# Output transposes two or three steps later and GpSimd products in smaller pieces in an eight-core decoder trunk

## The chip, the cores and the metric

The kernel runs on the 8 cores of one Trainium2 chip. Each core computes one of the 8 sequences of the batch through both layers, with all weights; the cores exchange nothing. The time is device microseconds from one execution's start to its end on the slowest core, and the time of a kernel is the median of several executions.

## The reference, cut to what matters

```python
for l in range(2):
    h = rms_norm(x, attn_norm_g[l])
    proj = h @ w_in[l]            # pool 512 | diff q, k, v 512 each | fox q, k, v 512 each | forget 8 | gates 3 * 1024
    y_pool = pool_mixer(u_pool, pool_w[l], pool_scale[l])     # running means over 2, 4, 8, 16 tokens, minus the token
    # differential attention: 4 heads of two 64-wide halves; q and k are normalized per 64, partly rotated
    a = masked_softmax(s1) - lam * masked_softmax(s2)
    o_diff = rms_norm(a @ dv, diff_subln_g[l]) * (1 - lam_init)
    # forgetting attention: 8 heads of 64, q and k normalized
    s = q @ k.T * scale + (F[:, None] - F[None, :])           # F = cumsum(log_sigmoid(forget logits))
    o_fox = masked_softmax(s) @ fv
    br = [y @ w_branch[l, n] for n, y in enumerate((y_pool, y_diff, y_fox))]
    x = x + sum(sigmoid(gates) * br) @ w_out[l]
    x = x + mixture_of_experts(rms_norm(x, ffn_norm_g[l]))    # top 1 of 4 groups, top 2 of its 4 experts
    x = x + sigmoid(rms_norm(x, ple_norm_g[l]) @ w_ple_gate[l]) * (p[l] @ w_ple[l])
```

A sequence has 2048 tokens of width 1024.

## The kernel before, in words

A layer is a row of stages: norm, attention, branches and output projection, routing and experts, embedding gate. Each engine has its own queue, written out in program order; `sig` objects are semaphores, and `e.wait_ge(*name.at(...))` makes the engine wait.

The attention stage works in 8 units. Units 0 to 3 are the differential heads, one each; units 4 to 7 are pairs of forgetting heads (the softmax units with decay). A unit's scores are cut into steps: 36 in units 0 to 3 (256 queries by 256 keys, both halves), 40 in units 4 to 7 (512 queries by 128 keys, two heads). All 304 steps stand in one list `FLAT`, after a lead-in of 30 steps without scores (the prologue), and `START[u]` is the first step of unit u. In step n TensorE issues the scores of step n+1 (`score_pe`), then the step's jobs, then the product of probabilities and values of step n-1 (`value_pe`); ScalarE takes exp of step n's scores; VectorE and GpSimd do what is due at fixed offsets.

The jobs of a step fill the gaps between scores. They belong to the next unit or to the pooling branch: "P", half of a projection of 128 tokens to q, k and v (`proj_pe`, L697; VectorE copies the bank out in `raw_dve`, L711 to L715); "K", the transposes of a group of 4 normalized q and k tiles (`qk_pe`, L810; copied by VectorE at L815); "U" and "W", the two products of the pooling branch (L602, copied by ScalarE at L622, and L611, copied by ScalarE at L617); "F", the sums of forget logits; and "Y", the transposes of a group of 4 normalized output tiles into yT (`y_pe`, L983; copied by VectorE at L988). P and U are spread evenly by `spread`, K comes 11 steps after its group's last projection, W 6 steps after its U, and Y at the steps that the table `Y_AT` lists by hand. All jobs take the two banks 6 and 7 in turn: `job_bank_free` makes a job wait until the job two before it in this order has been copied out. U's copy is issued by ScalarE two steps after the product, behind that step's exp; W's one step after.

Around the change: `square_act`, `sum_dve` (L732), `rstd_act` and `norm_qk_dve` (L749) normalize a group of 4 raw tiles, and `gain_pool` on GpSimd multiplies them by the gain into `TBQ`, 6 steps after the projection: in units 0 to 3 two products with the rotary tables (L769), one product over the 48 unrotated of 64 channels of all 4 tiles (L771) and two sums (L774, L775); in units 4 to 7 two products over 2 tiles each (L760). `decay_v_pool` multiplies the values of units 4 to 7 by the decays into `VP` (L801), four key tiles per instruction, in four portions q of a unit, ahead of the steps that use them. `out_dve` takes a finished output tile: in units 0 to 3 from a copy in SBUF (L923 to L943), in units 4 to 7 from the banks (L952, L956), and the next tile's first value product (L898) waits for that. `subnorm_pool` (L966, L968) and `subnorm_dve` (L975) finish a differential tile. The output slots `YSB` are two, in turn. The pooling branch's running sums are VectorE's L647 (one per doubling of the window), L658 takes the difference, L637 carries the last 16 columns over.

GpSimd also issues the weight loads of later units (`unit_load`, L674 to L676), of the pooling branch (L593) and the conversion of the expert weights (L680, L681).

Of the kernel before, what the change touches and what calls it, by code (L numbers as in the profile page):

```python
# [12 lines left out]
ALU = mybir.AluOpType  # L13
# [39 lines left out]
def build_program(NL, layer0):  # L53
    table = {"counting": True}
    emit(bass.Bass("TRN2", target_bir_lowering=False), NL, layer0, table)
    table["counting"] = False
    nc = bass.Bass("TRN2", target_bir_lowering=False)
    emit(nc, NL, layer0, table)
    return nc


def emit(nc, NL, layer0, table):
# [38 lines left out]
    with es:  # L101
        es.enter_context(nc.allow_non_contiguous_dma(reason="tiny per-layer parameter vectors"))

        def sb(name, shape, dt):
            return es.enter_context(nc.sbuf_tensor(name, list(shape), dt))
# [49 lines left out]
        qkg = [sb("qkg%d" % i, [128, 256], F32) for i in range(2)]  # L155
# [134 lines left out]
        UNITS = range(8)  # L290
# [6 lines left out]
        START = [flat_no[(u, 0)] for u in UNITS]  # L297
# [51 lines left out]
        U_AT = {n: [(k[1], k[2]) for k in v if k[0] == "U" and k[3]] for n, v in PARTS.items()}  # L349
        K_AT = {n + 11: v for n, v in GROUPS_AT.items() if v}  # L350
        W_AT = {n + 6: v for n, v in U_AT.items() if v}
        Y_AT = {START[u] + i: (u, g) for u in UNITS for i, g in (((10, 0), (17, 1), (28, 2)) if u < 4 else ((8, 0), (17, 1), (29, 2)))}
        Y_AT.update({START[u] + 7: (u - 1, 3) for u in UNITS if u})
        FORGET_STEP = 2
        SPAN = range(-LEAD, STEPS)

# [3 lines left out]
        def step_jobs(n):  # L360
            jobs = [("K", u, g) for u, g in K_AT.get(n, [])]
            if n in Y_AT:
                jobs.append(("Y",) + Y_AT[n])
            if n == FORGET_STEP:
# [336 lines left out]
        def group_before(u, g, n):  # L701
            return (u, g - n) if g >= n else (u - 1, g - n + 4)
# [48 lines left out]
        def gain_pool(e, li, u, g):  # L751
            raw = RAWG[g % 2]
            out = TBQ[g % 2]
            pu, pg = group_before(u, g, 2)
            if pu >= 0:
                e.wait_ge(*k_tp.at(li, pu, pg))
            e.wait_ge(*p_qn.at(li, u, g))
            if u >= 4:
                for t in range(0, 4, 2):
                    ins = e.tensor_tensor(out.rearrange("p (t c) -> p t c", t=4)[:, t:t + 2], raw.rearrange("p (t c) -> p t c", t=4)[:, t:t + 2], qkg[1][:].unsqueeze(1).to_broadcast([128, 2, 256]), ALU.mult)  # L760
                ins.then_inc(*p_qk.up(li, u, g))
                return
            r16 = raw.rearrange("p (h d) -> p h d", d=64)
            o16 = out.rearrange("p (h d) -> p h d", d=64)
            pu, pg = group_before(u, g, 1)
            if pu >= 0:
                e.wait_ge(*p_qk.at(li, pu, pg))
            for m, table in ((MC, CC), (MS, SS)):
                ins = e.tensor_tensor(m.rearrange("p (b h) c -> p b h c", h=2), r16[:, :, 0:16].rearrange("p (b h) c -> p b h c", h=2), table[:, 8 * g:8 * g + 8].unsqueeze(2).to_broadcast([128, 8, 2, 16]), ALU.mult)  # L769
            ins.then_inc(*p_rot.up(li, u, g))  # L770
            e.tensor_tensor(out.rearrange("p (t h d) -> p t h d", t=4, h=4)[:, :, :, 16:64], raw.rearrange("p (t h d) -> p t h d", t=4, h=4)[:, :, :, 16:64],  # L771
                            qkg[0][:].rearrange("p (h d) -> p h d", h=4)[:, :, 16:64].unsqueeze(1).to_broadcast([128, 4, 4, 48]), ALU.mult)
            e.wait_ge(*p_rot.at(li, u, g))
            e.tensor_tensor(o16[:, :, 0:8], MC[:, :, 0:8], MS[:, :, 8:16], ALU.subtract)  # L774
            e.tensor_tensor(o16[:, :, 8:16], MC[:, :, 8:16], MS[:, :, 0:8], ALU.add).then_inc(*p_qk.up(li, u, g))  # L775
# [11 lines left out]
        def decay_v_pool(e, li, u, q):  # L787
            n = 4 * (u - 4) + q - 2
            if n >= 0:
                e.wait_ge(*av_mm.at(li, 4 + n // 4, FLAST[n % 4]))  # L790
            e.wait_ge(*p_raw.at(li, u, 4 * q + 3))
            if u == 4 and q == 0:
                e.wait_ge(*decay_act.at(li))
                e.wait_ge(*ones_pool.at(li, 3))
            if u == 5 and q == 0:
                e.wait_ge(*ones_pool.at(li, 4))
            for T in (2 * q, 2 * q + 1):
                n = 2 * T + 2
                for a in range(0, n, 4):
                    b = min(n, a + 4)  # L800
                    ins = e.tensor_tensor(VP[T % 4][:, a:b], Vf[u % 2][:, a:b], decay[:, u - 4, a:b, :, T].unsqueeze(3).to_broadcast([128, b - a, 2, 65]), ALU.mult)  # L801
            ins.then_inc(*vp_pool.up(li, u, q))

# [268 lines left out]
        def attention_pool(e, li):  # L1072
# [19 lines left out]
            for n in SPAN:  # L1092
                u, i = FLAT[n] if n >= 0 else (-1, -1)
                if i == 1:
                    if u < 7:
                        weights_convert(e, li, u)
                if (u, i) in ((3, 1), (4, 5)):
                    e.wait_ge(*av_mm.at(li, u - 1, nsteps(u - 1) - 1))
                    if u == 4:
                        e.wait_ge(*o_dd.at(li, 3, 7))  # L1100
                    e.memset(Vf[(u + 1) % 2][:, :, :, 64:65], 1.0).then_inc(*ones_pool.up(li, u))
                if tile_end(n - 3) is not None and tile_end(n - 3)[0] < 4:
                    subnorm_pool(e, li, *tile_end(n - 3))
                if u >= 4 and i == 1:
                    decay_v_pool(e, li, u, 1)
                if u >= 4 and i == 6:
                    decay_v_pool(e, li, u, 2)
                if i == 7 and u < 6:
                    unit_load(e, li, u + 2)
                if u >= 4 and i == 14:  # L1110
                    decay_v_pool(e, li, u, 3)
                if (u, i) in ((5, 20), (7, 2)):
                    pooling_load(e, li, 2 if u == 5 else 3)
                if u == 6 and i == 20:
                    weights_convert(e, li, 7)
                for v, g in groups_at(n - 6):
                    gain_pool(e, li, v, g)
                if 3 <= u < 7 and i == 26:
                    decay_v_pool(e, li, u + 1, 0)
# [788 lines left out]
```

## Time and profile before

| | us |
|---|---|
| median of 3 runs | 2768.81 (2762.99 to 2795.5) |
| the profiled execution | 2770.31 |
| its span on the slowest core, 6 | 2768.8 |
| spans of the other cores | 2736.3 to 2753.1 |
| TensorE busy | 2327.6 |
| VectorE busy | 1508.2 |
| ScalarE busy | 1210.3 |
| GpSimd busy | 924.4 |

The profile is of one execution and shows core 6. Its span runs from the first to the last instruction; 1.5 us of the execution lie outside it. PE is TensorE's matmuls and PEld its weight loads, DVE is VectorE, ACT ScalarE, POOL GpSimd. Times of instructions in the rows are in us from the span's start unless marked ns.

### The profile page before, as it was taken

To read this page: it belongs to the slowest core of one execution; us is meant where nothing else is said; L and a number is where in the kernel's file an instruction comes from. 1 tells how busy PE (TensorE), PEld (TensorE's weight loads), DVE (VectorE), ACT (ScalarE), POOL (GpSimd) and SP (SyncE) were. 2 spreads that over 40 slices of the span, in tenths; PEclk is the share of its full clock that TensorE was granted. 3 is DMA by queue.
4 is the path that set the end of the run, shared out by engine and by line. 5 is a ranking of instruction groups with operands and counts; after the bars stand their busy time and mean duration, and the time that the engine had idled before them with its cause. 6 is when DMAs were issued, how large, how long until landed. Compare 5 with 4: busy or idle time off the path is not lost.

```text
span 2768.8 us, 51893 instructions; the slowest of 8 cores (2736.3 to 2768.8 us)
## 1 busy us (share of the span) xinstructions
PE 2327.6 (84%) x17330; PEld 1273.4 (46%) x17507; DVE 1508.2 (54%) x2960; ACT 1210.3 (44%) x1755; POOL 924.4 (33%) x1159
## 2 busy tenths in 40 slices
PE   3788888868899949996778888798789999499978
PEld 3455555544344424454344555455443444244544
DVE  3677665555354563332876667555633547433348
ACT  5466666654112342212665666566532124222235
POOL 5344455541111123222543444555411112232231
PEclk9899999989999969999898999899899999799989
DMA  8555555534634336786643333344246342458854
GB/s 164 63 58 58 59 58 62 62 36 62 116 44 47 49 118 217 210 234 218 184 95 58 59 59 59 58 62 93 17 69 121 39 40 69 141 200 244 261 185 165
DMA packets 209215, 291.71 MB, mean 105 GB/s; under 512 B 154544, under 2 KB 163264, under 8 KB 200256
## 3 DMA queue, kind: packets, MB, share of 16 engines
q0 software_dynamic: 177888, 211.82, 42.8%
q1 hardware_dynamic: 31072, 76.56, 7.9%
q8 instruction: 151, 2.47, 0.4%
q14 instruction: 104, 0.85, 0.1%
HBM read 336.86 MB, written 97.62 MB: 157 GB/s over the span
## 4 chain that ended last, share of the span: by engine, by line
PE 64%; DVE 14%; issue 10%; DMA 6%; ACT 3%; POOL 2%; another core or an unknown queue 1%; DVEq 1%; ACTq 0%; POOLq 0%; SPq 0%
PE PSa L697 11%; PE PSa L1171 10%; PE PSa L1561 5%; PE PSa L1530 5%; PE PSa L1176 5%; PE PSa L1540 5%; PE PSa L891 4%; DMA wsl<-w_branch 3%; PE PSa L844 3%; PE PSa L833 3%; PE PSa L898 2%; PE PSa L1645 2%; PE PSa L1187 2%; DVE PR L647 2%; PE PSa L602 1%
## 5 line engine op out<-in xcount | busy, mean ns | idle before, releaser
L697 PE MATMUL PSa<-wsl,hT 128*128 128x384 bf16 x1792 | 380.0, 340 | 37.2 <-DVE x_sb L713 12.4
L1171 PE MATMUL PSa<-hT,wsl 128*128 128x512 bf16 x1504 | 367.6, 385 | 24.5 <-DMA wsl<-w_branch 20.8
L1203 ACT ACTIVATE TB<-PSa 128x512 bf16<-128x512 f32 x192 | 114.6, 597 | 458.3 <-PE PSa L1171 437.2
L867 ACT ACTIVATE x_sb<-PSa 128x1024 bf16<-128x1024 f32 x224 | 226.8, 1026 | 146.0 <-PE PSa L844 106.3
L860 ACT ACTIVATE x_sb<-PSa 128x1024 bf16<-128x1024 f32 x224 | 226.2, 1024 | 86.9 <-PE PSa L833 85.9
L711 DVE COPY TFa<-PSa 128x256 f32<-128x256 f32 x256 | 107.9, 422 | 257.6 <-PE PSa L697 257.3
L1171 PEld LDWEIGHTS PSa<-hT,wsl 128*128 128x128 bf16 x1536 | 151.1, 99 | 210.4 <-issue 34.8
L697 PEld LDWEIGHTS PSa<-wsl,hT 128*128 128x128 bf16 x1792 | 152.7, 100 | 165.3 <-issue 105.5
L1176 PE MATMUL PSa<-yT,wsl 128*128 128x512 bf16 x752 | 195.2, 379 | 0.8
L801 POOL TENSOR_TENSOR R<-x_sb 128x520 bf16<-128x520 f32 (+1 forms) x160 | 169.3, 1089 | 60.7 <-PE PSa L898 60.7
L1151 POOL DMA_DIRECT2D wsl<-w_in x48 | 42.6, 888 | 429.3 <-PE PSa L1176 410.8
L1588 DVE TENSOR_TENSOR TFa<-TFa,PSa 128x512 f32<-128x512 f32 (+2 forms) x112 | 62.1, 554 | 225.7 <-PE PSa L1540 146.4
L898 PE MATMUL PSa<-R,x_sb 128*128 128x65 bf16 x2176 | 127.1, 200 | 66.1 <-DVE x_sb L956 59.3
L891 PE MATMUL PSa<-x_sb 128*128 128x129 bf16 x2176 | 181.6, 228 | 0.8 <-issue 0.4
L1224 DVE TENSOR_TENSOR TB<-TB,PSa 128x512 bf16<-128x512 bf16 x128 | 88.1, 688 | 166.0 <-PE PSa L1176 156.8
L891 PEld LDWEIGHTS PSa<-x_sb 128*128 128x128 bf16 x2176 | 150.3, 102 | 43.0 <-issue 20.7
L898 PEld LDWEIGHTS PSa<-R,x_sb 128*128 128x128 bf16 x2176 | 111.7, 102 | 105.5 <-issue 74.0
L1561 PE MATMUL PSa<-R,yT 128*128 128x512 bf16 x650 | 145.1, 381 | 11.5 <-DVE yT L1591 5.2
L760 POOL TENSOR_TENSOR x_sb<-TFa,qkg 128x512 bf16<-128x512 f32 x64 | 86.6, 1372 | 196.8 <-DVE TFa L749 196.8
L1573 ACT COPY TFa<-PSa 128x512 f32<-128x512 f32 (+2 forms) x56 | 26.8, 479 | 277.1 <-PE PSa L1536 214.8
L1530 PE MATMUL PSa<-yT,hT 128*128 128x512 bf16 (+2 forms) x756 | 135.0, 320 | 9.5 <-ACT TFa L1576 8.5
L1540 PE MATMUL PSa<-yT,hT 128*128 128x512 bf16 (+2 forms) x768 | 136.5, 322 | 2.1 <-DVE TFa L1588 1.3
(280 smaller groups left out, 4366.2 us busy)
## 6 DMA issues: line engine op xcount, KB each, us to landing
wgu_s<-moe_w_gu POOLq DMA_DIRECT2D x16, 2048.0 KB, 18.8
wsl<-w_in POOLq DMA_DIRECT2D x90, 256.0 KB, 5.4
x_sb<-x SPq DMA_DIRECT2D x8, 2048.0 KB, 12.0
wdn_s<-moe_w_dn POOLq DMA_DIRECT2D x16, 1024.0 KB, 25.1
y_s<-PR SPq DMA_DIRECT2D x28, 512.0 KB
h_s<-yT SPq DMA_DIRECT2D x32, 256.0 KB, 2.5
x_s<-x_sb SPq DMA_DIRECT2D x4, 2048.0 KB, 7.3
x_sb<-x_s SPq DMA_DIRECT2D x4, 2048.0 KB, 10.3
```

What stands on the lines that cost most here:

```text
L697: ins = e.matmul(bk[:, 0:384], hT[:, k, tsl(t)], wv[:, k, 0:384], start=(k == 0), stop=(k == 7))
L801: ins = e.tensor_tensor(VP[T % 4][:, a:b], Vf[u % 2][:, a:b], decay[:, u - 4, a:b, :, T].unsqueeze(3).to_broadcast([128, b - a, 2, 65]), A ...
L860: e.activation(P, PSa[:, b0:b0 + 2, :].rearrange("p b c -> p (b c)"), AF.Exp, scale=0.125).then_inc(*e_act.up(li, u, i))
L867: e.activation(P, PSa[:, b0:b0 + 2, :].rearrange("p b c -> p (b c)"), AF.Exp, scale=0.125).then_inc(*e_act.up(li, u, i))
L891: ins = e.matmul(pb[4 + j][:, a * 129:(a + 1) * 129], P[:, at:at + 128], Vd[u % 2][:, kb, :], start=(kb == 0 and a == 0), stop=(kb == 2 * ...
L898: ins = e.matmul(pb[4 + a][:, j * 65:(j + 1) * 65], P[:, at:at + 128], VP[(2 * T + j // 2) % 4][:, m, a, :], start=(m == 0 and j == 0), st ...
L1171: ins = e.matmul(pb[bg], wv[:, k, :], hT[:, k, qsl(q)], start=(k == 0), stop=(k == 7))
L1176: ins = e.matmul(pb[bb], wv[:, 8 + k, :], yT[:, n * 4 + k, qsl(q)], start=(k == 0), stop=(k == 3))
L1203: e.activation(TB[g % 2][:, 0:512], pb[2 * (g % 2)], AF.Sigmoid).then_inc(*gate_act.up(li, g))
L1530: ins = e.matmul(pb[2 * fc][:, 0:rows], wv[:, k, fc * 128:(fc + 1) * 128], hTs[:, k, 0:rows], start=(k == 0), stop=(k == 7))
L1540: ins = e.matmul(pb[2 * fc + 1][:, 0:rows], wv[:, k, 256 + fc * 128:256 + (fc + 1) * 128], hTs[:, k, 0:rows], start=(k == 0), stop=(k == 7))
L1561: ins = e.matmul(pb[4 + ix % 3], ACT4[:, c, tt * 128:(tt + 1) * 128], WD[c // 2][:, c % 2, cg * 512:(cg + 1) * 512], start=(c == 0), stop= ...
```

## The change

Three edits, nothing else.

The table of output transposes is changed: the transposes of output group 0 of a unit go from step 10 to step 12 in units 0 to 3 and from step 8 to step 11 in units 4 to 7; those of group 3, which run in the next unit, from its step 7 to its step 9. Groups 1 and 2 stay. The order in which jobs take the two banks follows from the table.

GpSimd's scaling of q and k by the gain is issued per tile: in units 4 to 7 four products of 256 columns instead of two of 512, in units 0 to 3 four products of 192 instead of one of 768. The rotary products and sums stay.

The decay products are issued per two key tiles (260 columns) instead of per four (520, with a rest of 260 where the count asks for it).

```diff
-        Y_AT = {START[u] + i: (u, g) for u in UNITS for i, g in (((10, 0), (17, 1), (28, 2)) if u < 4 else ((8, 0), (17, 1), (29, 2)))}
-        Y_AT.update({START[u] + 7: (u - 1, 3) for u in UNITS if u})
+        Y_AT = {START[u] + i: (u, g) for u in UNITS for i, g in (((12, 0), (17, 1), (28, 2)) if u < 4 else ((11, 0), (17, 1), (29, 2)))}
+        Y_AT.update({START[u] + 9: (u - 1, 3) for u in UNITS if u})
...
-                for t in range(0, 4, 2):
-                    ins = e.tensor_tensor(out.rearrange("p (t c) -> p t c", t=4)[:, t:t + 2], raw.rearrange("p (t c) -> p t c", t=4)[:, t:t + 2], qkg[1][:].unsqueeze(1).to_broadcast([128, 2, 256]), ALU.mult)
+                for t in range(4):
+                    ins = e.tensor_tensor(out[:, 256 * t:256 * t + 256], raw[:, 256 * t:256 * t + 256], qkg[1][:], ALU.mult)
...
-            e.tensor_tensor(out.rearrange("p (t h d) -> p t h d", t=4, h=4)[:, :, :, 16:64], raw.rearrange("p (t h d) -> p t h d", t=4, h=4)[:, :, :, 16:64],
-                            qkg[0][:].rearrange("p (h d) -> p h d", h=4)[:, :, 16:64].unsqueeze(1).to_broadcast([128, 4, 4, 48]), ALU.mult)
+            for t in range(4):
+                e.tensor_tensor(out.rearrange("p (t h d) -> p t h d", t=4, h=4)[:, t, :, 16:64], raw.rearrange("p (t h d) -> p t h d", t=4, h=4)[:, t, :, 16:64],
+                                qkg[0][:].rearrange("p (h d) -> p h d", h=4)[:, :, 16:64], ALU.mult)
...
-                for a in range(0, n, 4):
-                    b = min(n, a + 4)
+                for a in range(0, n, 2):
+                    b = a + 2
```

## Rows read from the trace of the kernel before

**Rows 1.** The page, busy time by engine, share of the span, instructions.
```profile
PE 2327.6 (84%) x17330; PEld 1273.4 (46%) x17507; DVE 1508.2 (54%) x2960; ACT 1210.3 (44%) x1755; POOL 924.4 (33%) x1159
```

**Rows 2.** Stretches of layer 0's attention: length, busy us by engine, clock, DMA.
```profile
core 6: us, PE busy (x) PEld busy (x) DVE busy (x) ACT busy (x) POOL busy (x), PEclk, DMA share, GB/s
...
96.00:376.00 280.00, 243.28 (x2501) 154.28 (x2500) 197.66 (x551) 177.67 (x228) 119.08 (x163) 0.92 0.55 60
376.00:658.00 282.00, 225.58 (x2223) 133.94 (x2247) 157.21 (x301) 172.57 (x230) 134.25 (x126) 0.92 0.50 53
```

**Rows 3.** TensorE's waits, 96 to 376 us, then 376 to 640: total, times, longest.
```profile
PE PSa L983 <- DVE x_sb L713: 8.0, 3, 3.2
...
PE PSa L898 <- DVE x_sb L956: 29.6, 8, 9.8
```

**Rows 4.** VectorE's lines with SBUF operands, whole span: count, ns min/median/max, starts.
```profile
L943 DVE SCALAR_TENSOR_TENSOR x_sb<-x_sb x128: 284/291/1641, 103.4 to 1751.6; 128x128 f32<-128x128 f32 x128
...
L975 DVE SCALAR_TENSOR_TENSOR x_sb<-x_sb,sm,subg x128: 335/345/4511, 112.6 to 1754.4; 128x128 bf16<-128x128 f32 x128
...
L658 DVE SCALAR_TENSOR_TENSOR PR<-PR x24: 691/858/3923, 430.0 to 2018.8; 128x512 bf16<-128x512 f32 x24
...
L647 DVE TENSOR_TENSOR PR<-PR x80: 696/706/2982, 405.6 to 2017.9; 128x527 f32<-128x527 f32 x32, 128x526 f32<-128x526 f32 x24, 128x524 f32<-128x524 f32 x16, 128x520 f32<-128x520 f32 x8
```

**Rows 5.** Timeline, unit 1: start, length, in brackets idle time before and its releaser.
```profile
176.66 1.85 POOL L771 TENSOR_TENSOR x_sb<-TFa,qkg 128x768 bf16<-128x768 f32 x1
177.03 1.63 DVE L943 SCALAR_TENSOR_TENSOR x_sb<-x_sb 128x128 f32<-128x128 f32 x1 [0.18 <-DVE x_sb L936]
...
183.73 0.59 PE L983 MATMUL PSa<-ident_b,x_sb 128*128 128x128 bf16 x4 [2.80 <-DVE x_sb L713]
```

**Rows 6.** Timeline, unit 7, around its step 13.
```profile
611.16 4.07 DVE L647 TENSOR_TENSOR PR<-PR 128x527 f32<-128x527 f32 x3
611.39 3.28 POOL L760 TENSOR_TENSOR x_sb<-TFa,qkg 128x512 bf16<-128x512 f32 x2 [13.82 <-DVE TFa L749]
...
615.40 1.30 DVE L658 SCALAR_TENSOR_TENSOR PR<-PR 128x512 bf16<-128x512 f32 x1 [0.17 <-DVE PR L647]
...
618.00 0.60 PE L898 MATMUL PSa<-R,x_sb 128*128 128x65 bf16 x8 [5.14 <-DVE x_sb L956]
```

**Rows 7.** Timeline, unit 7, around its step 5.
```profile
587.92 6.10 DVE L647 TENSOR_TENSOR PR<-PR 128x527 f32<-128x527 f32 x3
...
591.32 6.25 POOL L801 TENSOR_TENSOR R<-x_sb 128x520 bf16<-128x520 f32 x6
594.20 3.92 DVE L658 SCALAR_TENSOR_TENSOR PR<-PR 128x512 bf16<-128x512 f32 x1 [0.17 <-DVE PR L647]
...
599.42 0.60 PE L898 MATMUL PSa<-R,x_sb 128*128 128x65 bf16 x8 [9.80 <-DVE x_sb L956]
```

**Rows 8.** GpSimd's groups by shape (busy us, mean ns), then L801's min/median/max.
```profile
L801 POOL TENSOR_TENSOR R<-x_sb 128x520 bf16<-128x520 f32 x128 | 148.5, 1181 | 53.9 <-PE PSa L898 53.9
L760 POOL TENSOR_TENSOR x_sb<-TFa,qkg 128x512 bf16<-128x512 f32 x64 | 86.6, 1372 | 196.8 <-DVE TFa L749 196.8
...
L771 POOL TENSOR_TENSOR x_sb<-TFa,qkg 128x768 bf16<-128x768 f32 x32 | 61.3, 1916 | 0.0
...
L801 POOL TENSOR_TENSOR R<-x_sb 128x260 bf16<-128x260 f32 x32 | 23.1, 721 | 6.8 <-PE PSa L898 6.8
...
L801 POOL TENSOR_TENSOR R<-x_sb x160: 616/1062/2049, 353.5 to 1990.5; 128x520 bf16<-128x520 f32 x128, 128x260 bf16<-128x260 f32 x32
```

**Rows 9.** Timeline ahead of unit 0: GpSimd's L771 and TensorE's transposes of q, k.
```profile
76.75 1.81 POOL L771 TENSOR_TENSOR x_sb<-TFa,qkg 128x768 bf16<-128x768 f32 x1
...
79.52 0.61 PE L810 MATMUL PSa<-ident_b,x_sb 128*128 128x128 bf16 x8 [4.17 <-POOL x_sb L775]
...
90.60 0.86 PE L810 MATMUL PSa<-ident_b,x_sb 128*128 128x128 bf16 x8 [3.59 <-POOL x_sb L775]
```

**Rows 10.** Timeline of TensorE, two jobs behind ScalarE's copies of banks 6 and 7.
```profile
424.90 0.81 PE L697 MATMUL PSa<-wsl,hT 128*128 128x384 bf16 x4 [1.80 <-ACT PR L622]
...
605.67 1.02 PE L602 MATMUL PSa<-hT,R 128*128 128x512 bf16 x4 [1.40 <-ACT yT L617]
```

## The prediction

> **What bounds the kernel now.** I read the busy table first [rows 1]: TensorE is busy for 84% of the span, VectorE for 54%, GpSimd for 33%. So the change, which makes GpSimd's work longer and moves TensorE's transposes without removing any, can only move the time through TensorE's idle stretches in the two attention stages. The stretches come next [rows 2]: the softmax units of layer 0 (u 4 to 7, 376 to 658 us) leave TensorE idle for 56 us, the differential units (96 to 376 us) for 37 us; layer 1's stages show the same stalls in the same order. The waits of the same stretches name what ends that idleness [rows 3]: in the softmax units 29.6 of it ends with VectorE's L956 in eight places, in the differential units with VectorE's L713 (copy of a projection tile out of its bank), mostly ahead of a transpose of the output (L983) or of q and k. TensorE waits for VectorE's queue; GpSimd itself is waited for only ahead of the units.
>
> Then I asked why VectorE is late. Its operations that read two SBUF operands have medians far below their maxima [rows 4]: L943 291 ns and 1641, L975 345 and 4511, L658 691 at least and 3923 at most, L647 706 and 2982. Beside each long one lies GpSimd work. In [rows 5] L943 begins 0.37 us into GpSimd's L771 and ends 0.14 us after it: 1.63 us for 0.29 of work. In [rows 6] the three L647 take 4.07 instead of 2.1 and L658 takes 1.30 instead of 0.69, each let in as a GpSimd instruction ends, GpSimd waiting in its turn (3.28 us for two L760 that take 2.5 alone). Operations that read PSUM (L711, L956) never show it. So one long GpSimd instruction is one long hold of VectorE, and in the softmax units the held operations stand right ahead of L952 and L956, for which TensorE waits (5.14 us behind those of [rows 6]). In [rows 7] the hold is worse: L658 starts at 594.20, 0.3 us before one of the six L801 ends, and isn't let in there, nor behind the next two; it takes 3.92 us, and TensorE stands for 9.80 us.
>
> The Trainium skill's page "SBUF — State Buffer", section "SBUF: two separate sides", calls the port pair that the two engines share an exclusive lock, held for a whole instruction by whoever starts first. By this rule, [rows 5] and [rows 6] agree; the hold over three ends in [rows 7] does not follow from it.
>
> **The change part by part.** *GpSimd's cost.* L801 takes 1.18 us at 520 elements and 0.72 at 260 in the mean, holds included; unheld, the median of both forms together is 1.06 and the least 0.62 [rows 8]. So two halves cost 1.24 for 1.06, and one more instruction costs 0.18. L801: 128 more instructions, +23 us. L760: 64 products of 512 become 128 of 256, +11 us. L771: 32 of 768 (1.81 us unheld, [rows 9]) become 128 of 192, 3 x 0.18 = 0.54 each, +17 us. Together +51 us on an engine that is busy for 924 of 2769; in the units K transposes stand five steps behind the scaling and the decay products four to eleven steps ahead of their use (a step is 1.5 to 1.9 us), so 1 to 2 us more is hidden; without that cover it would be the whole 51. It isn't hidden ahead of the units: there TensorE waits for the scaling twice a layer, 4.17 and 3.59 us [rows 9], and each grows by 0.54: 4 x 0.54 = **+2.2 us**.
>
> *Shorter holds in the softmax units.* Per layer I count 16 held operations that stand ahead of a TensorE stall (like the four of [rows 6] ahead of 5.14 us), without those of [rows 7]; they are held for 0.75 us in the mean. With pieces of 0.62 to 0.71 us the next end comes 0.25 to 0.35 us after the arrival of an operation that follows another one, so 0.45 is saved each: 16 x 0.45 x 2 layers = 14 us at best. More pieces also mean more of VectorE's other operations held, for longer stretches of GpSimd; nothing at all saved is the other end. I take two thirds, as the holds of [rows 6] are the typical ones: **-9.6 us**.
>
> *The long hold of [rows 7].* VectorE's four operations take 10.02 us there and 5.37 in [rows 6]; unheld they would take 2.8. If the shorter pieces let them in at each end, 4.7 to 6 us a layer go; if the hold stays, the six L801 become 12 pieces and it grows by 6 x 0.18 = 1.1 us. Ends -12 and +2.2. Nothing in the arrival 0.3 us before an end is made rarer by shorter pieces, so the forecast leaves it at **0**.
>
> *The differential units.* The hold of L943 in [rows 5] is ahead of both stalls of TensorE there, three times a layer. It arrives 0.37 us into L771; a piece of 192 is 0.59 long, so it comes 0.22 us before the piece ends, the phase at which [rows 7] was not let in. Let in, the two L943 lose 0.5 us instead of 1.6, and L975 behind them some 0.4 more: -0.7. Not let in, they stand until L771's four pieces and the two sums end, +1.4. Ends for 6 places: -4 and +8; between them I take **0**.
>
> *The later transposes.* Each unit job on TensorE takes bank 6 or 7 in turn, and waits for the copy of the job two before it. In a differential unit the output transpose at its step 7 waits 2.80 us for the copy of projection tile 0 [rows 5]; when it goes to step 9, the job behind K at step 7 is the half tile of the next projection, and that is then the second job after the same tile: it waits for the same L713. The stall of 2 to 3 us passes on, nothing is gained; so does the one of the first transpose of unit 0. In unit 7 the 1.40 us wait of L602 for L617 goes [rows 10], since the job two before it is then K; the transpose that goes to step 11 now stands two jobs behind a pooling product whose copy is due in the same step: 0 to 1.8, I take 0.4 (such a pair in unit 6 shows no gap). In unit 6 the order turns so that the projection tile of step 12 stands one step after a pooling product and waits for ScalarE's copy of its bank; such a pair costs 1.80 us [rows 10]. Per layer -1.4 + 0.4 + 1.8 = 0.8, both: **+1.6 us**. The transposes themselves (0.4 us each) and VectorE's copies stay. The output's buffer is read one step before VectorE writes it again (step 9 against 10, and 11 or later elsewhere), in the order of both queues, so that adds no wait; were it to, VectorE and what is queued behind it would stand for a step of 1.9 us. The queues of DMA issues on GpSimd are delayed by 1 to 2 us and fill weights that are used a unit later.
>
> **The sum.** 2.2 - 9.6 + 0 + 0 + 1.6 = -5.8 us. The profiled execution took 2770.3 (span 2768.8), 1.5 above the median of 2768.8, so on the median 2763.
>
> **The rivals.**
> *Let in at every end.* If the pieces work as [rows 5] and [rows 6] show, everywhere, the long hold goes too: -5.8 - 12 - 4 = -22 and the other third of the softmax term, -4.8: -27, at 2742; half of it, where some phases miss, 2752. For it: most held operations end as a GpSimd instruction does. Against it: [rows 7] and L975's 4511 ns [rows 4]. The rule of the State Buffer page named above would have it so, as the lock falls free at each end. Chance 0.27.
> *Longer holds: slower.* An operation that arrives in the last 0.3 us of a GpSimd product and finds another product behind it is held over several. Place: VectorE's pooling sums and subnorms beside L801 and L760. With 1.06 us products 28% of arrivals fall in that stretch, with 0.62 us ones 48%; a miss costs 3.2 us [rows 7], up to the 9.3 us that 15 pieces of the longest group take. It decides from two misses more per layer ahead of a TensorE stall (2 x 2 x 3.2 = 13 against 5.8 saved); with those and the +8 of the differential units the time is 2769 - 5.8 + 13 + 8 = 2784. Against it: VectorE's operations that follow each other arrive early in a piece. Chance 0.22.
> *Hidden anyway.* TensorE's stall of L898 is taken up by ScalarE, which has 173 us of work in the 282 [rows 2], or by the next bank: only the prologue and bank terms stay, 2769 + 3.8 = 2773. Chance 0.11.
> The forecast, 2763, has 0.40.
>
> **How the numbers follow.** The range takes in the full price of the first rival and that of the second short of its last us, and some 2 us of spread between medians: 2742 to 2783. Two per cent is 55 us, about what a measurement of this kernel can tell from no change; only several holds of the longest kind in every unit, or TensorE's waits almost gone, would pass it: 0.01 faster, 0.97 within, 0.02 slower.
>
> **What would show it.** GpSimd's busy time grows by about 50 us, with L801 at 0.62 unheld. VectorE's L647 and L658 in the units at 1.0 us or less, the wait of L898 for L956 at 20 to 26 us in 376 to 658 instead of 29.6; in [rows 5]'s place L697 waits instead of L983. A new wait of L697 for ScalarE's pooling copy in unit 6, none of L602 for L617. The prologue's K stalls at 4.7 and 4.1. Wrong would be: L943's or L975's maxima grown, more holds over several ends, or L898's waits unchanged with shorter holds.

## The result and the profile after

The changed kernel takes 2733.9 us (median of 5, from 2727.8) against 2763.0 (from 2758.5) for the kernel before: a ratio of 0.9884, interval 0.9861 to 0.9907. That is faster by 1.2%, some 32 us, where 5.8 us were forecast, and it lies below the stated range. The profiled execution's slowest core spans 2732.5 us. Some 6 us of the distance to the forecast's 2763 lie in its base: it took 2768.8 for the kernel before, which measured 2763.0 beside the changed one. In some executions four of the cores are granted a lower clock and run longer; ratios and stages here are of executions without that, and where a version has too few of them its stages stand alone.

Where the time went is seen by cutting each core's trace at the first projection of a layer, the first score of unit 0, the first score of unit 4 and the first branch product. The table gives the median of the eight cores for the lengths between, in us; every version of the experiments is in it, and versions in which nothing of a stage was touched show its scatter (differential units in the seven versions with L771 whole and the transposes at their old steps: 272.9 to 275.3 in layer 0, 272.7 to 273.3 in layer 1).

| kernel | prologue, layer 0 / 1 | differential units | softmax units | median span |
|---|---|---|---|---|
| before | 30.2 / 30.2 | 275.3 / 272.8 | 285.5 / 287.6 | 2748.1 |
| changed | 31.9 / 31.5 | 272.1 / 271.1 | 272.0 / 272.4 | 2716.8 |
| y_only | 31.5 / 30.2 | 272.2 / 271.0 | 289.2 / 288.9 | 2755.0 |
| pieces_only | 31.5 / 31.5 | 272.2 / 271.6 | 266.2 / 267.6 | 2710.0 |
| pieces_only_again | 31.5 / 31.5 | 274.6 / 271.9 | 267.0 / 267.7 | 2710.1 |
| gain_only | 31.5 / 31.5 | 273.5 / 272.0 | 275.0 / 274.1 | 2720.7 |
| decay_only | 30.9 / 30.6 | 272.9 / 272.8 | 267.1 / 270.4 | 2706.7 |
| fox_pieces | 30.9 / 30.2 | 275.1 / 272.9 | 266.9 / 267.6 | 2712.6 |
| y_fox0_back | 32.3 / 31.5 | 274.2 / 269.7 | 268.8 / 269.4 | 2714.5 |
| two_series | 30.2 / 30.2 | 274.7 / 272.7 | 275.3 / 275.4 | 2724.7 |
| decay_eight | 30.2 / 30.8 | 273.5 / 273.3 | 294.5 / 294.4 | 2765.6 |
| whole_in_prologue | 30.2 / 30.2 | 273.8 / 272.3 | 266.9 / 268.3 | 2709.5 |
| decay_one_tile | 30.2 / 30.2 | 274.4 / 273.2 | 271.1 / 272.5 | 2719.6 |
| decay_memset | 30.2 / 30.2 | 274.4 / 272.7 | 264.3 / 262.6 | 2701.0 |

So 28.7 us of the change's gain lie in the softmax units of the two layers, 4.9 in the differential ones (3.2 in layer 0, which is of the size of the scatter there, 1.7 in layer 1, which is outside it), and the prologues give 3 back. Nothing else moved.

Not all of it is TensorE's waiting. In the softmax units TensorE's idle time falls by 11.2 and 11.7 us (52.4 and 52.7 before; 14.5 and 13.8 less in pieces_only), and its busy time, with the same instructions, by 1.4 and 2.7 us (232.5 and 233.4 before; 4.8 and 3.5 less in pieces_only). The granted clock goes with the waits: it is at its lower level, 1.2 GHz, for 46.6 and 49.5 us of these units before, for 34.1 and 31.2 in the changed kernel and for 26.2 and 30.8 in pieces_only. On core 6 of the kernel before it falls to that level at 592.6 us, 3 us into the wait of 9.80 us of [rows 7], and rises 3.4 us after TensorE has begun again. By these rows a long wait costs its length and, behind it, some time at the lower level. (All medians of the eight cores, layer 0 and layer 1; idle and busy time don't add up to the lengths exactly.) The changed kernel's line beside the second one of [rows 2]:

```profile
372.00:644.00 272.00, 230.64 (x2238) 132.81 (x2237) 142.72 (x299) 171.77 (x228) 148.87 (x214) 0.93 0.54 58
```

The page of the changed kernel, busy time by engine: GpSimd has 48 us more (972.5 against the 924.4 of [rows 1]), VectorE 51 us less with the same 2960 instructions.

```profile
PE 2337.3 (86%) x17507; PEld 1268.4 (46%) x17507; DVE 1457.3 (53%) x2960; ACT 1211.2 (44%) x1755; POOL 972.5 (36%) x1447
```

VectorE's shorter time is shorter holds: the same lines as in [rows 4], of the changed kernel (line numbers are one higher behind L769, so L944 is L943 before, L976 is L975). Count, ns min/median/max.

```profile
L944 DVE SCALAR_TENSOR_TENSOR x_sb<-x_sb x128: 284/291/669, 106.5 to 1726.7; 128x128 f32<-128x128 f32 x128
...
L976 DVE SCALAR_TENSOR_TENSOR x_sb<-x_sb,sm,subg x128: 339/346/840, 114.9 to 1729.0; 128x128 bf16<-128x128 f32 x128
...
L658 DVE SCALAR_TENSOR_TENSOR PR<-PR x24: 691/856/960, 424.0 to 1982.1; 128x512 bf16<-128x512 f32 x24
...
L647 DVE TENSOR_TENSOR PR<-PR x80: 696/708/1200, 399.7 to 1981.3; 128x527 f32<-128x527 f32 x32, 128x526 f32<-128x526 f32 x24, 128x524 f32<-128x524 f32 x16, 128x520 f32<-128x520 f32 x8
```

Medians are as before; the maxima of 1.6 to 4.5 us are 0.7 to 1.2 now. The whole time in which VectorE's operations stand over their unheld length is 53 us instead of 102 (each operation's length less the least of its line and shape, where that is over 0.12 us). In the place of [rows 7], unit 7 around its step 5, the timeline of the changed kernel reads:

```profile
576.65 4.16 POOL L760 TENSOR_TENSOR x_sb<-TFa,qkg 128x256 bf16<-128x256 f32 x4
576.73 3.49 DVE L647 TENSOR_TENSOR PR<-PR 128x527 f32<-128x527 f32 x3
...
580.39 0.96 DVE L658 SCALAR_TENSOR_TENSOR PR<-PR 128x512 bf16<-128x512 f32 x1 [0.17 <-DVE PR L647]
...
582.65 0.41 PE L899 MATMUL PSa<-R,x_sb 128*128 128x65 bf16 x8 [4.22 <-DVE x_sb L957]
```

The four VectorE operations take 4.45 us, where they took 10.02, and TensorE's wait is 4.22 instead of 9.80. GpSimd's four L760 take 4.16 in turn, as each of them now waits for VectorE once. In [rows 6]'s place the same four operations take 3.95 us for 5.37, and the wait is 2.71 for 5.14:

```profile
594.86 2.99 DVE L647 TENSOR_TENSOR PR<-PR 128x527 f32<-128x527 f32 x3
...
598.03 0.96 DVE L658 SCALAR_TENSOR_TENSOR PR<-PR 128x512 bf16<-128x512 f32 x1 [0.17 <-DVE PR L647]
...
600.29 0.60 PE L899 MATMUL PSa<-R,x_sb 128*128 128x65 bf16 x8 [2.71 <-DVE x_sb L957]
```

TensorE's waits over the softmax units of layer 0 of the changed kernel (370 to 642 us; total, times, longest) answer to [rows 3]: 29.6 us for L956 have become 15.2 for the same line, and to two waits for ScalarE's L622 (3.6 us before, 1.8 the longest) two more have come.

```profile
PE PSa L899 <- DVE x_sb L957: 15.2, 9, 5.1
PE PSa L697 <- ACT PR L622: 5.7, 3, 2.1
...
PE PSa L984 <- ACT PR L622: 2.0, 1, 2.0
```

Ahead of unit 0 ([rows 9]) and in unit 1 ([rows 5]) the timeline of the changed kernel shows L771, now L772, in four pieces, and what waits behind:

```profile
77.20 2.24 POOL L772 TENSOR_TENSOR x_sb<-TFa,qkg 128x192 bf16<-128x192 f32 x4
...
80.40 1.01 PE L811 MATMUL PSa<-ident_b,x_sb 128*128 128x128 bf16 x8 [4.60 <-POOL x_sb L776]
...
92.74 1.01 PE L811 MATMUL PSa<-ident_b,x_sb 128*128 128x128 bf16 x8 [4.26 <-POOL x_sb L776]
```

```profile
179.33 2.38 POOL L772 TENSOR_TENSOR x_sb<-TFa,qkg 128x192 bf16<-128x192 f32 x4
179.69 0.42 DVE L944 SCALAR_TENSOR_TENSOR x_sb<-x_sb 128x128 f32<-128x128 f32 x1 [0.18 <-DVE x_sb L937]
...
180.04 0.66 DVE L944 SCALAR_TENSOR_TENSOR x_sb<-x_sb 128x128 f32<-128x128 f32 x1
...
182.77 0.61 PE L811 MATMUL PSa<-ident_b,x_sb 128*128 128x128 bf16 x8 [3.00 <-POOL x_sb L776]
...
185.75 1.44 PE L697 MATMUL PSa<-wsl,hT 128*128 128x384 bf16 x4 [2.37 <-DVE x_sb L713]
```

L943 takes 0.42 us in the first, for the 1.63 before, but the K transposes now wait 3.00 us for GpSimd's last sum (before: 2.80 for VectorE's L713), and the projection tile has inherited the transpose's wait.

### The profile page after: what moved, and what is told of

It is laid out like the page before. It is cut to its first block, busy times and chain, and to the rows that moved or that the text cites. A ratio compares the mean times of both kernels' runs of the same rounds, so it can differ in the third digit from the quotient of the medians.

```text
span 2732.5 us, 52358 instructions; the slowest of 8 cores (2703.3 to 2732.5 us)
## 1 busy us (share of the span) xinstructions
PE 2337.3 (86%) x17507; PEld 1268.4 (46%) x17507; DVE 1457.3 (53%) x2960; ACT 1211.2 (44%) x1755; POOL 972.5 (36%) x1447
## 4 chain that ended last, share of the span: by engine, by line
PE 64%; DVE 14%; issue 8%; DMA 6%; POOL 3%; ACT 2%; another core or an unknown queue 1%; DVEq 1%; ACTq 0%; POOLq 0%; SPq 0%
PE PSa L697 11%; PE PSa L1172 10%; PE PSa L1562 5%; PE PSa L1531 5%; PE PSa L1541 5%; PE PSa L1177 5%; PE PSa L892 3%; DMA wsl<-w_branch 3%; PE PSa L1646 2%; PE PSa L834 2%; PE PSa L845 2%; PE PSa L1188 2%; PE PSa L899 2%; DVE PR L647 2%; PE PSa L602 1%
## 5 line engine op out<-in xcount | busy, mean ns | idle before, releaser
L697 PE MATMUL PSa<-wsl,hT 128*128 128x384 bf16 x1792 | 374.3, 336 | 49.5 <-DVE x_sb L713 23.3
L697 PEld LDWEIGHTS PSa<-wsl,hT 128*128 128x128 bf16 x1792 | 151.5, 99 | 176.8 <-issue 116.6
L802 POOL TENSOR_TENSOR R<-x_sb 128x260 bf16<-128x260 f32 x288 | 191.0, 697 | 55.0 <-PE PSa L899 54.5
L760 POOL TENSOR_TENSOR x_sb<-TFa,qkg 128x256 bf16<-128x256 f32 x128 | 97.2, 788 | 150.5 <-DVE TFa L749 150.5
L1574 ACT COPY TFa<-PSa 128x512 f32<-128x512 f32 (+2 forms) x56 | 26.9, 480 | 275.4 <-PE PSa L1537 214.1
```

Of the source, the lines that this page charges most:

```text
L697: ins = e.matmul(bk[:, 0:384], hT[:, k, tsl(t)], wv[:, k, 0:384], start=(k == 0), stop=(k == 7))
```

## The experiments

The theory after the result: all of the gain is VectorE held for less time by GpSimd's products. Its rivals: that the places of the transposes carry part of it; that only the few long holds count, not the many short ones; that the length of an instruction matters less than the moment at which VectorE arrives.

### One part at a time

**y_only**: the kernel before with the two `Y_AT` lines of the change.

> The kernel before with the later output transposes alone. Theory A (the whole gain is VectorE held for shorter times by GpSimd's products): ratio 1.000 (0.998 to 1.002), the softmax units of a layer stay at 285 to 288 us, VectorE's L658 and L975 keep their maxima of 3.9 and 4.5 us, and a new wait of some 2 us of L697 for ScalarE's L622 shows in unit 6. Theory B (the transposes' places carry part of it, as banks 6 and 7 are taken in another order): ratio 0.997 or less, with the differential units 3 us shorter a layer, which is what the changed kernel shows there.

Measured 1.0024 (1.0004 to 1.0043), a little slower, softmax units 3.7 and 1.3 us longer. L975 and L658 keep maxima of 4.5 and 3.9 us. The timeline in unit 1 shows the stall passed on as the prediction said, from the transpose to the projection tile:

```profile
181.22 1.01 PE L810 MATMUL PSa<-ident_b,x_sb 128*128 128x128 bf16 x8 [2.81 <-DVE x_sb L713]
...
184.93 1.44 PE L697 MATMUL PSa<-wsl,hT 128*128 128x384 bf16 x4 [2.69 <-DVE x_sb L713]
```

and in 376 to 662 us TensorE's waits have the two for ScalarE that the changed kernel has:

```profile
PE PSa L697 <- ACT PR L622: 5.7, 3, 2.1
...
PE PSa L983 <- ACT PR L622: 2.0, 1, 2.0
```

The later transposes give no gain on the whole, which is theory A. One half of theory B came all the same: the differential units are 3.1 and 1.8 us shorter here. In layer 0 that says little, as they are 2.4 shorter in a version with nothing of them changed (decay_only); in layer 1 no core of the seven such versions is below 271.9, and six of the eight are here. So the transposes give some 2 us there and take more in the softmax units.

**pieces_only**: the changed kernel with the old `Y_AT`.

> The changed kernel with the output transposes at their old steps: the GpSimd pieces alone. Theory A: ratio 0.987 to 0.990 against before, so all of the change's 0.988 or a little more, softmax units at 270 to 272 us a layer. Theory B: 0.991 or more, the difference in the differential units.

> The changed kernel with the output transposes at their old steps once more, for its ratio: 0.984 to 0.987 if the transposes' new steps cost 4 to 6 us a layer as the stages say (272.0 and 272.4 us against 266.2 and 267.6); 0.988 or more if that was chance of one execution.

The first has its stages alone, 266.2 and 267.6 us in the softmax units; the second a ratio of 0.9864 (0.9824 to 0.9905) and 267.0 and 267.7. So the pieces alone take 39 us off the softmax units, and the transposes put 10 back (by the stages; the ratios of this and of the changed kernel overlap). Of TensorE's waits for L622 3.6 us in two places are left, as in the kernel before.

**gain_only**, the kernel before with the scaling of q and k (L760 and L771) per tile:

```diff
-                for t in range(0, 4, 2):
-                    ins = e.tensor_tensor(...[:, t:t + 2], ...[:, t:t + 2], ..., ALU.mult)
+                for t in range(4):
+                    ins = e.tensor_tensor(out[:, 256 * t:256 * t + 256], raw[:, 256 * t:256 * t + 256], qkg[1][:], ALU.mult)
...
-            e.tensor_tensor(...[:, :, :, 16:64], ...[:, :, :, 16:64], qkg[0]..., ALU.mult)
+            for t in range(4):
+                e.tensor_tensor(...[:, t, :, 16:64], ...[:, t, :, 16:64], qkg[0]..., ALU.mult)
```

> The kernel before with only the scaling of q and k in pieces of one tile. Theory A: the holds by L760 fall from some 9 to 5 us a layer; the holds behind L801 stay, the one of 4.5 us on L975 too; the one of unit 7 (L647 and L658, 10.0 us) may go as its start moves. Softmax units 5 to 8 us shorter a layer, the prologue 1.5 longer: ratio 0.996 to 0.998. Theory C (the long holds were L801's shape and not its phase): the holds of 4.5 and of 10 us stay, softmax units only 3 us shorter, ratio 0.999 to 1.000.

Measured 0.990 (0.9865 to 0.9936): more than expected, softmax units 10.5 and 13.5 us shorter. The long hold of unit 7 has gone, with L658's maximum at 1298 ns; that of L975 ahead of unit 4 stays:

```profile
L976 DVE SCALAR_TENSOR_TENSOR x_sb<-x_sb,sm,subg x128: 341/347/4504, 113.6 to 1730.8; 128x128 bf16<-128x128 f32 x128
```

The decay products of both places are unchanged in this version. In unit 7 the hold went because VectorE no longer meets them: between four short L760 the three L647 are let in one by one, and L658 starts 1.3 us before L593 ends, GpSimd's DMA issue ahead of the six L801, and has ended when the first of these starts (so on all cores and in both layers). Before, the third L647 started 0.25 us ahead of that end, and L658 inside the products. So here the moment of arrival ended the hold, with the products as they were.

**decay_only**, the decay products per two tiles alone:

```diff
-                for a in range(0, n, 4):
-                    b = min(n, a + 4)
+                for a in range(0, n, 2):
+                    b = a + 2
```

> The kernel before with only the decay products in pieces of two key tiles. Theory A and C: all holds over 2 us go, L975's maximum under 1.5 us, unit 7's stall of 9.8 us falls to 5, softmax units 8 to 11 us shorter a layer, differential units and prologue as before: ratio 0.992 to 0.994. If long holds came from the phase of arrival alone, some remain, at other places, and the gain is under 6 us a layer.

Measured 0.9899 (0.9847 to 0.995), softmax units 18.4 and 17.2 us shorter, well over the 8 to 11 expected. Holds over 1.8 us are gone everywhere; those of all VectorE operations sum to 68 us, for 102. The parts don't add: 12 and 18 us a layer alone, 19.7 together. Either of them ends the long hold of unit 7 (TensorE's wait of 9.80 us is 3.80 in gain_only and 4.68 in two_series, below, which cuts the decay products there), which accounts for 5 to 6 of the 10 us counted twice.

### How much the long holds were

**two_series**: the kernel before with two-tile pieces in the two portions behind the long holds alone.

```diff
-                for a in range(0, n, 4):
-                    b = min(n, a + 4)
+                piece = 2 if (u, q) in ((4, 1), (7, 2)) else 4
+                for a in range(0, n, piece):
+                    b = min(n, a + piece)
```

> The kernel before with the decay products in pieces of two tiles in two of the 16 portions of a layer alone: portion 1 of unit 4 and portion 2 of unit 7, which lie behind the holds of 4.5 us on L975 and of 3.9 on L658. If the shape of the instructions in that series makes the long hold: both go, unit 7's stall falls from 9.8 to some 5 us, the stall of 2.4 us ahead of unit 4 too, softmax units 7 to 8 us shorter a layer (278 us), ratio 0.994. If the phase of arrival makes it: the hold of L975 stays, as nothing ahead of it changes, and 0 to 5 us go.

Measured 0.9931 (0.990 to 0.9962), softmax units 10.2 and 12.2 us shorter, where 7 to 8 were expected from the two stalls: TensorE's idle time is 8.1 and 8.7 us shorter, the rest is its busy time and the clock. This is over half of the pieces' gain, with 16 of the 288 instructions that the whole change adds to GpSimd. What makes a hold long is told by the place of L975, ahead of which nothing differs. First the timeline of the kernel before:

```profile
365.45 0.63 POOL L680 DMA_DIRECT2D wgu_s<-moe_w_gu  x1
365.68 4.78 DVE L975 SCALAR_TENSOR_TENSOR x_sb<-x_sb,sm,subg 128x128 bf16<-128x128 f32 x2 [0.95 <-POOL sm L968]
...
366.07 0.53 POOL L681 DMA_DIRECT2D wdn_s<-moe_w_dn  x1
...
366.61 3.69 POOL L801 TENSOR_TENSOR R<-x_sb 128x520 bf16<-128x520 f32 x4
```

and of two_series, where L975 is L976 and L801 is L802:

```profile
371.16 0.63 POOL L680 DMA_DIRECT2D wgu_s<-moe_w_gu  x1
371.39 0.98 DVE L976 SCALAR_TENSOR_TENSOR x_sb<-x_sb,sm,subg 128x128 bf16<-128x128 f32 x2 [0.94 <-POOL sm L969]
...
371.79 0.53 POOL L681 DMA_DIRECT2D wdn_s<-moe_w_dn  x1
...
372.32 4.11 POOL L802 TENSOR_TENSOR R<-x_sb 128x260 bf16<-128x260 f32 x7
```

VectorE's pair begins 0.23 us into GpSimd's L680 in both. Behind it stand products of 520 columns in the first, and it takes 4.78 us; of 260 in the second, and it takes 0.98. The moment of arrival is the same, so it didn't make this hold: the instructions queued behind did. It is no chance of one core either. The second of the pair starts 0.50 us into L680 and takes 4.5 us on all cores and in both layers of the four versions with four or eight tiles behind it (4.2 with eight), and never over 2 us in the others.

Unit 7 shows the same. L593 is GpSimd's DMA issue ahead of the products; the third L647 starts 0.25 us before it ends in both kernels and takes 2.98 us before and 0.94 in two_series. Of the kernel before, beside [rows 7]:

```profile
590.32 0.97 POOL L593 DMA_DIRECT2D TB<-w_in  x1
```

and of two_series:

```profile
584.73 4.05 DVE L647 TENSOR_TENSOR PR<-PR 128x527 f32<-128x527 f32 x3
...
587.12 0.97 POOL L593 DMA_DIRECT2D TB<-w_in  x1
588.12 7.40 POOL L802 TENSOR_TENSOR R<-x_sb 128x260 bf16<-128x260 f32 x11
588.96 0.85 DVE L658 SCALAR_TENSOR_TENSOR PR<-PR 128x512 bf16<-128x512 f32 x1 [0.17 <-DVE PR L647]
...
591.11 0.41 PE L899 MATMUL PSa<-R,x_sb 128*128 128x65 bf16 x8 [4.68 <-DVE x_sb L957]
```

**decay_eight**: pieces of up to eight tiles in the kernel before.

```diff
-                for a in range(0, n, 4):
-                    b = min(n, a + 4)
+                for a in range(0, n, 8):
+                    b = min(n, a + 8)
```

> The kernel before with decay products of up to eight key tiles (1040 columns), half as many: the suspected cost doubled. Theory A: pieces of 1.9 us hold VectorE's L647 and L658 for up to 1.7 us instead of 0.7 to 0.9, or several in a row; GpSimd's own busy time falls by 10 us, holds grow from 102 to some 130 us, softmax units 5 to 15 us longer a layer, ratio 1.004 to 1.011. If only the count of instruction ends matters little and the long holds alone cost: 285 to 288 us as before, ratio 1.00.

Measured 1.0071 (1.0017 to 1.0126), softmax units 9.0 and 6.8 us longer, holds 115 us. GpSimd has 17 us less to do and the kernel is slower; L975's hold is there again (4237 ns).

**decay_one_tile**: L771 whole, transposes at their old steps, decay pieces of one tile.

```diff
-                for a in range(0, n, 2):
-                    b = a + 2
+                for a in range(0, n):
+                    b = a + 1
```

> As the version with L771 whole (266.9 and 267.6 us in the softmax units), but decay products of one key tile, 130 columns. Theory A (every hold ahead of a TensorE wait counts): GpSimd busy 50 us more, holds by L801 fall from 13 to 5 us, softmax units 264 to 266 us. Theory E (the gain of two-tile pieces was that no hold passes over an instruction's end any more, and the rest of TensorE's waits is VectorE's and ScalarE's own work): no change, 266 to 268. If GpSimd becomes late with the decays: over 268, with waits of L898 for L801.

Missed by every theory: 271.1 and 272.5 us, 4 to 5 us a layer slower than with two tiles (fox_pieces, below). GpSimd is not late with the decays: no wait of L898 for L801 is among TensorE's larger ones. It is late with something else: the transposes of q and k wait for its L760 for 4.6 us in 376 to 640 us (core 1), where fox_pieces has 0.8 (core 5), and this is some half of what is lost. The other half is VectorE's: holds over many instructions are back, in new places. Lines of VectorE in this version:

```profile
L658 DVE SCALAR_TENSOR_TENSOR PR<-PR x24: 691/693/959, 424.1 to 1986.4; 128x512 bf16<-128x512 f32 x24
...
L647 DVE TENSOR_TENSOR PR<-PR x80: 698/707/5387, 401.1 to 1985.5; 128x527 f32<-128x527 f32 x32, 128x526 f32<-128x526 f32 x24, 128x524 f32<-128x524 f32 x16, 128x520 f32<-128x520 f32 x8
```

and its timeline in unit 7, where three L647 take 6.90 us for 2.1 inside a row of 30 short products, and the pooling product L611 waits 4.66 us behind them:

```profile
596.04 10.90 POOL L801 TENSOR_TENSOR R<-x_sb 128x130 bf16<-128x130 f32 x30
...
602.22 6.90 DVE L647 TENSOR_TENSOR PR<-PR 128x527 f32<-128x527 f32 x3
...
610.58 0.59 PE L611 MATMUL PSa<-PR,poolw 128*128 128x512 bf16 x1 [4.66 <-DVE yT L988]
```

The first of the three takes 5.3 us and passes over some thirteen ends of GpSimd's products. So pieces can be too small as well.

**decay_memset**: the bound from below.

```diff
-                    ins = e.tensor_tensor(VP[T % 4][:, a:b], Vf[u % 2][:, a:b], decay[:, u - 4, a:b, :, T].unsqueeze(3).to_broadcast([128, b - a, 2, 65]), ALU.mult)
+                    ins = e.memset(VP[T % 4][:, a:b], 1.0)
```

> The kernel before with each decay product replaced by a fill of the same columns of VP with ones (so the values of units 4 to 7 are left out of the attention's result): GpSimd writes but reads nothing. A bound for what decay products cost by their holds. Theory A (VectorE is held only while GpSimd reads SBUF or is busy for long): no hold of over 1 us by these instructions, L975's maximum under 1.5 us, softmax units 262 to 268 us a layer, so at most some 4 us below the two-tile pieces. If it is 250 or less, the decay products cost in another way than by holds.

Softmax units 264.3 and 262.6 us (prologue 30.2, differential units 274.4 and 272.7), 2.8 and 7.8 us below decay_only, which differs from it in the decay products alone. So the two-tile pieces take off 18.4 of 21.2 and 17.2 of 25.0 us. This is one execution, and its cores differ by more than those of other versions (259.9 to 273.5 us in layer 0). What is left of the holds is beside L760: L658's maximum is 1502 ns, L975's 1390. The fill is also shorter than the product (GpSimd is busy for 821 us), so this run alone doesn't tell reading from length.

### The transposes' places, and a better version

**y_fox0_back**: the changed kernel with group 0 of units 4 to 7 at step 8.

```diff
-... else ((11, 0), (17, 1), (29, 2)))}
+... else ((8, 0), (17, 1), (29, 2)))}
```

> The changed kernel with one entry of the table undone: output group 0 of units 4 to 7 at step 8 again. If the loss of the later transposes in the softmax units (272.0 us against 266.2 with the pieces alone) is the order in which banks 6 and 7 are taken there, so that a projection and a transpose stand two jobs behind a pooling product: the waits of 2.1 us (L697 for L622, unit 6) and 2.0 us (the transpose for L622, unit 7) go and the units take 266 to 268 us. If it is the transposes of group 3 at step 9 that cost: 271 to 272 us as in the changed kernel.

268.8 and 269.4 us: 3.2 and 3.0 back, of the 4.7 to 5.8 that the transposes cost. The two waits for L622 that the change brought are gone (of L697 and the transposes, 3.6 us in two places are left, for 7.7 in four):

```profile
PE PSa L697 <- ACT PR L622: 3.6, 2, 1.8
...
PE PSa L602 <- ACT PR L622: 1.5, 2, 1.3
```

The second line is over half of the 1.8 to 2.6 us a layer by which this version is still above the pieces alone: there L602 waits 0.2 us for L622 in this stretch.

**fox_pieces**: pieces_only with L771 whole.

```diff
-            for t in range(4):
-                e.tensor_tensor(...[:, t, :, 16:64], ...[:, t, :, 16:64], qkg[0]..., ALU.mult)
+            e.tensor_tensor(...[:, :, :, 16:64], ...[:, :, :, 16:64], qkg[0]..., ALU.mult)
```

> The changed kernel with the output transposes at their old steps and L771 (the scaling of the differential units) whole again; decay products and L760 in the new pieces. Theory A (only the holds in the softmax units matter, L771's pieces give nothing in the differential units and cost 1.3 to 1.5 us ahead of unit 0): softmax units 266 to 268 us a layer, differential units 272 to 275, prologue 30.2; ratio 0.984 to 0.987 against before, and faster than the changed kernel by 10 to 14 us. Theory D (L771's pieces carry part of the gain): differential units 3 us or more longer than in the changed kernel, ratio 0.988 or more.

Measured 0.9877 (0.9842 to 0.9912): softmax units 266.9 and 267.6, prologue at 30.9 and 30.2, differential units 275.1 and 272.9. The intervals of this and of the changed kernel overlap; by the stages it gains 10 us in the softmax units and 2 in the prologues and loses 4.8 in the differential ones, of which the 1.8 in layer 1 is outside the scatter. Against pieces_only, which has L771 in four pieces and is otherwise the same, layer 1's differential units are 1.0 to 1.3 us longer and the prologues 1 us shorter: L771's pieces give about as much as they cost.

**whole_in_prologue**: pieces_only with L771 whole for the two groups ahead of unit 0.

```diff
+            step = 4 if u == 0 and g < 2 else 1
-            for t in range(4):
+            for t in range(0, 4, step):
```

> The changed kernel with the output transposes at their old steps and with L771 whole for the two groups of unit 0 that are scaled ahead of the units; all other pieces as changed. Expected from the stages measured so far: prologue 30.2 us, differential units 271 to 273, softmax units 266 to 268 a layer; ratio 0.983 to 0.986, the shortest of all versions, 10 to 16 us below the changed kernel. If the pieces of L771 don't matter in the differential units, it equals the version with L771 whole: 0.985 to 0.988.

Measured 0.9852 (0.9813 to 0.9891), the lowest ratio of all: prologue 30.2, softmax units 266.9 and 268.3. By its stages it is some 9 us below the changed kernel (9.2 less in the softmax units, 3 in the prologues, 2.9 more in the differential units; the median span is 7.3 us shorter); as ratios the intervals overlap.

## Why the prediction was wrong

*What bounds the kernel* held: TensorE's idle stretches end with VectorE, which is held by GpSimd's products. The wait of L898 for L956 fell even further than the 20 us given as its lower end.

*The long hold of [rows 7]* is the step that failed. The forecast set it at 0, with ends of -12 and +2.2, because an arrival 0.3 us before an instruction's end was taken as the cause, and shorter pieces don't make that rarer. The chain starts one operation earlier, at the third L647, which arrives 0.25 us before L593 ends. two_series has that arrival, and the one of L975, unchanged, and both are let in without a long hold when the products queued behind are of 260 columns; it takes 10.2 + 12.2 = 22 us off the softmax units. The hold on L975 in front of unit 4 was read in [rows 4] and its stall not priced at all: it stands ahead of the stall of 2.4 us there. The first rival had this step right; its -27 is 2 to 5 us short of the measured gain of 29 to 32, and 6 us more of the distance from its 2742 to 2733.9 are the base.

*The clock* had no term, though [rows 2] show 0.92 in both stretches. A hold was priced as the wait behind it alone; with the pieces alone 8.3 of the 39 us are TensorE's busy time, which fell with the time at the lower clock.

*The short holds* were mis-sized: -9.6 was taken of 14; the pieces' 39 us less the 22 of the long holds leave 17, over the forecast's upper end; in TensorE's idle time they leave 11.5. That is a difference of versions, so it also holds what either part does to the other.

*GpSimd's cost* was right: +51 us forecast, 48 measured, hidden in the units; the prologue's K waits went from 4.17 and 3.59 to 4.60 and 4.26, +1.1 us in layer 0 and so +2.2 over both as forecast (the stages say 3.0, and versions with nothing of the prologue changed differ there by up to 1.3 a layer).

*The differential units* were set at 0 between -4 and +8: L943 was let in early in a piece, and the K transposes then waited 3.00 us for GpSimd instead of 2.80 for VectorE. -4.9 measured, just outside the lower end; layer 0's 3.2 may be scatter, layer 1's 1.7 are not, and by y_only, and by pieces_only against fox_pieces, the transposes and L771's pieces both shorten layer 1.

*The later transposes* had the right mechanism for most of it and the wrong size: the stall passed on to the projection tile at 2.37 us, the wait of 2.1 us in unit 6 is there (1.80 forecast), the transpose of unit 7 waits 1.98 (0.4 taken, from a range up to 1.8), L602's 1.40 is gone. Forecast +1.6, measured +10 with the pieces in (5 with the long holds, y_only). y_fox0_back gives 6 of the 10 back. In the other 4, with group 3 at step 9, L602 waits for L622 for 1.5 us in layer 0 where 0.2 were, a wait that the forecast didn't count; the rest, about 1 us a layer, isn't explained.

*The second rival* (longer holds, slower) did not come at two tiles. Holds over several ends did come back at one, in a version that is 4 to 5 us a layer slower than two tiles and still faster than the kernel before.

**What stays open**: by what rule VectorE is let in between GpSimd's instructions. Length and arrival alone don't give it: products of 520 and 1040 columns behind a DMA issue hold an operation of VectorE over up to four of them, 260 do not, 130 hold others over some thirteen ends with no DMA issue between. Whether it is their reading or their length wasn't separated.

## What to carry to other kernels

Look for VectorE's lines whose maximum is several times the median, and put GpSimd's instructions of that moment beside them; what they cost is the wait of TensorE behind the held operation, with what the clock loses behind a long wait, and not GpSimd's busy share. Cut GpSimd's products where VectorE's held operations stand ahead of such a wait, measure two or three sizes (here 8, 4, 2 and 1 tiles gave 294, 286, 267 and 271 us in the softmax units of layer 0, the last with L760 cut as well), and leave them whole where TensorE waits for GpSimd itself. When a job is moved in an order in which two banks alternate, every later job inherits another wait: price each by its releaser before the table is changed.

## What the runs showed that was not expected

VectorE, held, isn't always let in when GpSimd's instruction ends: it passed over three ends with products of 1.06 us [rows 7] and over some thirteen with products of 0.40 us, and over none with 0.62 us. The Trainium skill's page "SBUF — State Buffer", section "SBUF: two separate sides", has the pair of ports locked for the whole instruction of whoever starts first; the lengths of the alternating operations agree (the 4.16 us of four L760 that take 2.9 alone), the holds over several instructions don't follow from that rule. The parts of the change don't add (12 and 18 us a layer alone, 19.7 together), in part because one long hold can be ended by either.
